# Unread TensorE products at many SBUF places in the short rest behind the down projection

### Which function is being tuned?

```python
def conv_gated_ffn(h, w_gate, w_up, w_conv, w_down):
    g = causal_dwconv(h @ w_gate, w_conv)
    return (jax.nn.silu(g) * (h @ w_up)) @ w_down      # w_down: 5632 x 2048

def first_block(...):
    ...
        f = conv_gated_ffn(rmsnorm(h, g_pre_ffn[layer]), w_gate[layer], w_up[layer],
                           w_ffn_conv[layer], w_down[layer])
        h = h + rmsnorm(f, g_post_ffn[layer])
    return h[:, N_META:]
```

### What does the change do?

Between the gathering of the squares and `spread_factor`, three plain products are replaced by two new functions. The first makes 128 groups of twelve products (four steps of `three`): 80 groups of 258 columns, 32 of 272 and 16 of 256. The moving operand begins at one of five places and the weights at one of sixteen, within 256 bytes; all of them are read from `ahl`. The second makes twelve products in each of four forms: columns that lie two apart, rows of 16 that lie 20 apart, plain columns with changing weights, and plain columns with the same weights. All of them write one PSUM bank that nothing reads.

```diff
+        def unread_places():
+
+            places = [(258, m, s) for m in (0, 2, 4, 6, 8) for s in range(0, 64, 4)]
+            places += [(272, m, s) for m in (0, 4) for s in range(0, 64, 4)]
+            places += [(256, 4, s) for s in range(0, 64, 4)]
+            for n, m, s in places:
+                for k in range(4):
+                    rh, rl = [ahl[:, 104 + m + FT * S * h + 320 * k:104 + m + FT * S * h + 320 * k + n] for h in range(2)]
+                    lh, ll = [ahl[:, 1448 + s + FT * S * h + 128 * k:1448 + s + FT * S * h + 128 * k + 128] for h in range(2)]
+                    three(ps[4][:, 0:n], lh, ll, rh, rl, True, True)
+
+        def unread_forms():
+
+            rows = [ah[:, k, 0:128] for k in range(4)]
+            apart = ahl[:, PAD_A:PAD_A + 2 * S].rearrange("p (k t) -> p k t", t=2)[:, :, 0]
+            short = ahl[:, PAD_A:PAD_A + 20 * 16].rearrange("p (k t) -> p k t", t=20)[:, :, 0:16]
+            square = ps[4][:, 0:S].rearrange("p (k t) -> p k t", t=16)
+            for n in range(12):
+                t.matmul(ps[4][:, 0:S], rows[n % 4], apart, start=True, stop=True)
+            for n in range(12):
+                t.matmul(square, rows[n % 4], short, start=True, stop=True)
+            for n in range(12):
+                t.matmul(ps[4][:, 0:S], rows[n % 4], ah[:, 5, :], start=True, stop=True)
+            for n in range(12):
+                t.matmul(ps[4][:, 0:S], rows[0], ah[:, 5, :], start=True, stop=True)
+
...
         t.wait_ge(o_sq, 32)
         token_squares(S, 5)
-        keep_busy(ps[6][:, 0:128], 3)
+        unread_places()
+        unread_forms()
         spread_factor(S, 3)
         keep_busy(ps[6][:, 0:128], 8)
```

### What did one profiled run look like?

The page is one execution under the profiler, slowest core; times in us unless marked ns, Lnnn a source line. Parts: engine busy times, 40 slices in busy tenths (PEclk is TensorE's granted clock), DMA queues, the critical chain, the costliest instruction groups (busy, mean ns, idle before and its releaser), DMA issues.

```text
span 3167.0 us, 58853 instructions
## 1 busy us (share of the span) xinstructions
PE 3154.0 (100%) x24156; PEld 3013.5 (95%) x24156; DVE 2148.7 (68%) x3507; ACT 1824.4 (58%) x2611; POOL 459.2 (14%) x321
## 2 busy tenths in 40 slices
PE   9999999999999999999999999999999999999998
PEld 9999999999999999999999999999999888888887
DVE  7987486666665477665666699855555666668886
ACT  6566464444444455545454478877777544456565
POOL 0001200000000000000000057777771000000000
PEclk9999999999999999999999999999999999999999
DMA  6444557666666656545566577778776777776655
GB/s 226 150 146 134 184 180 236 225 223 231 226 202 194 193 173 206 163 154 167 187 193 201 191 193 194 197 194 194 194 195 194 242 243 241 242 228 223 210 188 171
DMA packets 229420, 627.78 MB, mean 198 GB/s; under 512 B 59328, under 2 KB 78624, under 8 KB 229024
## 3 DMA queue, kind: packets, MB, share of 16 engines
q1 hardware_dynamic: 192144, 623.60, 60.6%
q0 software_dynamic: 36864, 0.15, 3.2%
q10 hardware_dynamic: 144, 0.26, 0.0%
HBM read 601.27 MB, written 21.10 MB: 197 GB/s over the span
## 4 chain that ended last, share of the span: by engine, by line
PE 98%; DVE 1%; ACT 0%; DMA 0%; issue 0%; POOL 0%; SPq 0%; DVEq 0%; ACTq 0%; POOLq 0%
PE ps L983 32%; PE ps L984 31%; PE ps L985 31%; PE ps L1056 0%; DVE wl L1553 0%; PE ps L1257 0%; PE ps L1280 0%; PE ps L1277 0%; PE ps L1024 0%; PE ps L1453 0%; PE ps L1291 0%; PE ps L1281 0%; DMA raw<-in_in1k 0%; PE ps L1109 0%; PE ps L1058 0%
## 5 line engine op out<-in xcount | busy, mean ns | idle before, releaser
L2398 ACT CAST wh<-raw 128x1024 fp32r<-128x1024 f32 (+3 forms) x1094 | 1137.3, 1040 | 1029.6 <-PE ps L985 1007.7
L1553 DVE TENSOR_TENSOR wl<-raw,wh 128x1024 fp32r<-128x1024 f32 (+2 forms) x863 | 1037.1, 1203 | 365.8 <-ACT wh L2398 363.4
L983 PE MATMUL ps<-xh,wh 128*128 128x256 f32 x3088 | 854.8, 277 | 0.5 <-issue 0.5
L985 PE MATMUL ps<-xh,wl 128*128 128x256 f32 x3088 | 850.0, 275 | 0.0
L984 PE MATMUL ps<-xl,wh 128*128 128x256 f32 x3088 | 849.9, 275 | 0.0
L983 PE MATMUL ps<-xw,wh 128*128 128x258 f32 (+2 forms) x2096 | 591.7, 282 | 1.8 <-issue 1.1
L985 PE MATMUL ps<-xw,wl 128*128 128x258 f32 (+2 forms) x2096 | 587.7, 280 | 0.0
L983 PEld LDWEIGHTS ps<-xh,wh 128*128 128x128 f32 x3088 | 579.8, 188 | 4.3 <-issue 1.6
L984 PEld LDWEIGHTS ps<-xl,wh 128*128 128x128 f32 x3088 | 579.9, 188 | 1.1 <-issue 1.0
L985 PEld LDWEIGHTS ps<-xh,wl 128*128 128x128 f32 x3088 | 579.7, 188 | 0.0
L2933 POOL DMA_INDIRECT table<-w_loose x256 | 398.2, 1556 | 809.3 <-DVE w_loose L2233 656.5
(11 more groups left out here) (425 smaller groups left out, 4700.4 us busy)
## 6 DMA issues: line engine op xcount, KB each, us to landing
raw<-in_peer_u SPq DMA_DIRECT2D x256, 512.0 KB
raw<-in_peer_v SPq DMA_DIRECT2D x236, 512.0 KB
raw<-in_w_in SPq DMA_DIRECT2D x172, 512.0 KB
raw<-in_w_up SPq DMA_DIRECT2D x82, 512.0 KB
raw<-in_w_gate SPq DMA_DIRECT2D x80, 512.0 KB
raw<-in_w_down SPq DMA_DIRECT2D x80, 512.0 KB
raw<-in_w_out SPq DMA_DIRECT2D x64, 512.0 KB
table<-tmp SPq DMA_DIRECT2D x32, 512.0 KB, 6.5
```

What stands on the lines that cost most here:

```text
L983: t.matmul(o, lh, rh, start=start, stop=False)
L985: return t.matmul(o, ll, rh, start=False, stop=stop)
L1553: v.tensor_tensor(part_at(wl, i), raw[:, i % RN, 0:cols(i)], high.bitcast(F32), ALU.subtract).then_inc(lo, 1)
L2398: last = s.copy(part_at(wh, i), raw[:, i % RN, 0:cols(i)])
```

### How long did it take before?

| what | value |
|---|---|
| time, median of 2 (range) | 3168.57 us (3167.75 to 3169.38) |
| the profiled execution's own time | 3168.76 us |
| its span in the profile | 3167.0 us |
| PE busy | 3154.0 us, 24156 products |
| DVE busy | 2148.7 us |
| ACT busy | 1824.4 us |
| mean granted TensorE clock | 0.999 |
| DMA | 627.78 MB, mean 198 GB/s |
| chain that ended last | PE 98%, DVE 1% |

### Faster or slower?

New time over old: 1.0605, so slower.

| what | before | after |
|---|---|---|
| time, median (range) | 3168.57 us (3167.75 to 3169.38) | 3360.14 us (3360.09 to 3360.19) |
| ratio, 95% interval | | 1.0605 (1.0588 to 1.0622) |
| span of the profiled execution | 3167.0 us | 3358.3 us |
| mean granted TensorE clock | 0.999 | 0.999 |

A forecast was written before the change was run, and what follows sets the result against it. The prediction took TensorE, working in order, to bound the kernel. New products' issue time of 187.6 us, less 0.3 us for three plain products and about one for the hole, plus 3 us for places, gave 3358 us, range 3346 to 3376.

The forecast's parts named there:

- TensorE as the bound, and work in order: In the rest, TensorE bounds the kernel and works in order; new products ahead of the spreading add their whole issue time.
- A hole of about one microsecond that hides nothing of note: TensorE's idle time between gathering the squares (1139.19) and spreading the factor (1140.79); about one us comes off the sum.
- The three plain products: Plain products removed by the change ahead of the spreading; 0.3 us was taken off the sum for them.
- Nothing comes back later: Behind the products, VectorE and ScalarE can only fill three split buffers, and the next stage's rows wait for the factor.
- The distances of the starts: One more product costs the distance of two starts, 0.1130 to 0.1244 us by columns; the new products sum to 187.6 us.
- places that might cost more: Some weights' places or columns two apart may cost more: 5% on all would add 9 us; 3 us added as likeliest.
- The 960 products of 258 columns: New products ahead of the spreading, put at 2.23/19 = 0.1174 us each, 112.7 us in all.
- The 192 of 256 columns: New products ahead of the spreading, put at the down stage's 130/1150 = 0.1130 us each, 21.7 us in all.
- The columns that lie two apart: One of the four forms, put at 0.113 us a product like the others, though noted as possibly costing more.
- the 48 products: New products in the four forms ahead of the spreading, put at 0.113 us each, 5.4 us in all.
- The 272 columns: The 384 new products of 272 columns, put at 1.12/9 = 0.1244 us each, 47.8 us in all.

### Why was the prediction right, and which of its terms were too small?

The kernel took 3360.14 us where 3358 was forecast, with a range from 3346 to 3376.

**The main cause is the issue time of 1584 products (the distance from each start to the next) in TensorE's queue, which was full before and after.** They took 193.28 us from the first start to the spreading of the factor behind them, in place of about one microsecond. The kernel became 191.57 us slower, and VectorE waited 192.7 us for that one product. With the products at the pairs of places taken out, and the 48 in the four forms left, the kernel took 3174.91 us, 6.3 us above the kernel before, about what the forms take by themselves (7.03 us, less the 1.13 us replaced). With all 1536 products at 256 columns they took 5.1 us less, and the kernel 5.4 us less (3354.74 us).

**TensorE as the bound, and work in order: right.** In the rest it was busy 188.00 of 188 us, at full clock. The forecast gave as its reason that the products stand ahead of the spreading of the factor. That names the wait in this kernel, but the place decides nothing: with all of them behind the spreading the time was 3361.48 us. There ScalarE waited 195.14 us for a split buffer (one of three that hold the weights of the next products) that TensorE had to empty.

**A hole of about one microsecond that hides nothing of note: right.** With the products moved behind the spreading, TensorE stood idle for 0.99 us ahead of it again. The three plain products that the forecast took off at 0.3 us are six in the trace; with the hole 1.13 us fell away where the forecast had 1.3.

**Nothing comes back later: right.** From the next stage's first product to its mean of squares it took 36.62 us before (1143.78 to 1180.40) and 36.65 us after (1335.45 to 1372.10).

```profile
1143.78 0.36 PE L983 MATMUL ps<-xh,wh 128*128 128x256 f32 x1 [0.49 <-issue]
1180.40 1.13 PE L1024 MATMUL ps<-mt,ones 128*128 128x256 f32 x4 [0.38 <-DVE mt L1575]
```

```profile
1335.45 0.35 PE L983 MATMUL ps<-xh,wh 128*128 128x256 f32 x1 [0.49 <-issue]
1372.10 1.13 PE L1050 MATMUL ps<-mt,ones 128*128 128x256 f32 x4 [0.37 <-DVE mt L1602]
```

**The distances of the starts: the mechanism right, the sizes too small.** The sum was 187.6 us, the measured one 193.28 us. The forecast added 3 us for places that might cost more, as a guess and not from a row; without it the time would have come out 5.1 us too low, with it 2.1 us. Three terms were off:

- The 960 products of 258 columns were put at 0.1174 us, read in the gate and up stage, and took 0.1201 (115.3 us where 112.7 were forecast). Another stage of the same trace, that of the first block's output projection, would have said so. Its windows row before the change has 258-column products alone, 40.00/336 = 0.119 us, and by their starts 0.1200 us (the row also counts the products under way at its start):

```profile
340.00:380.00 40.00, 40.00 (x336) 40.00 (x335) 17.06 (x14) 19.59 (x30) 12.01 (x8) 1.00 0.55 183
```

- The 192 of 256 columns were put at the down stage's 0.1130 us and took 0.1182. Few places in the tile of the new products have that low distance. With 96 products of 256 columns in a row at each of sixteen places of the weights, three places had 0.1134 to 0.1138 us and thirteen 0.1172 to 0.1200, at full clock and with VectorE, ScalarE and GpSimd idle. With 258 columns at the same places none came below 0.1167.
- The columns that lie two apart were put at 0.113 us and took 2.75/12 = 0.229, twice the 1.42/12 = 0.118 of plain ones. That makes 1.4 of the 1.6 us by which the 48 products were sized too small (7.04 us against 5.4).

The 272 columns were sized well: 48.2 us against 47.8.

For the gap of a single product at full clock the Trainium skill, page "TensorE: Matmul & The Clock Gate", section "Back-to-back issue gap", gives N/2.4 + 2.5 ns. For 256 columns that makes an estimated 109.2 ns. The trace differs for a stream in which each product has its own weights: 113.4 ns at the best places and 118.2 on average over the 192 products of 256 columns in the change. The measurement decides; an estimate by that formula would have put the 1536 products some 10 ns each too low.

### What carries over to other kernels?

Work added to an engine whose queue is full costs its issue time wherever it is put; work out how much it is before asking where to put it, and look for the buffer that stops the other engines if it goes elsewhere. Read what one more instruction costs as the distance of two starts, and read it in more than one stage: here products of the same form differed by 6% between places in SBUF. Before making products shorter, see in a trace whether they become cheaper at all, and whether the granted clock stays up.

### What did the runs show of the hardware?

- The distance of the starts falls into short repeating patterns: 113, 113, 114 ns in turn at three of sixteen places of the weights with 256 columns, 117, 117, 122, 124 at another, 120 throughout at a fifth, all with the moving operand at one place. One place needed ten products to enter the low pattern, and another held 116 to 118 ns through twelve products in one kernel and the low pattern through 96 in another. That the place of the weights bears on the distance is shown, as two kernels have the same mean within 1.5 ns at fourteen of the sixteen; that it alone decides is not so, and the mechanism is not shown.
- Products of fp32r with 128 columns started 0.112 us apart at full clock, as near as those with 256 at the best places, and 0.213 us apart at half clock, where 256 columns took 0.214. The Trainium skill, page "TensorE: Matmul & The Clock Gate", section "Back-to-back issue gap", gives about 81 ns for a sustained stream at N=128; the nineteen products here, at full clock, were slower than that.
- In the one execution recorded, a long row of such 128-column products went with a granted clock of 0.50 (1.2 GHz), at a PE that counts as 100% busy, and the time rose by 140.6 us over that of the full columns (3500.69 against 3360.14).
- Columns two apart (8 bytes) took twice the time of neighbours, 0.229 us against 0.118 at full clock. Behind the row of 128-column products the same twelve ran at half clock and again started 0.229 us apart, so the granted clock did not set their time. The page "SBUF — State Buffer" of the Trainium skill, in its note on cachelines (section "Door 1: The DMA port swizzle"), expects full bandwidth where a line of 16 bytes is hit at least twice, which such columns do. The measurement differs for TensorE's moving operand in fp32r.
